# A sequence-mixing block in one kernel: the chunk steps of the blocks without output as one overlapping stream

## The diff under test

- The chunk steps of blocks 0 to 8 are laid into one stream in which block b starts at slot 12 b, so the last seven slots of a block lie beside the first seven of the next. A stage takes 12 slots: five beside the projections, seven beside the convolutions.
- In block 8, projections h and c and the z gate are reordered, the lanes run beside the stream's last block without output, and its own chunk steps start in the same stream.
- New waits protect the buffers now held longer (M, ktok, kT, v); the squares of k of block 8 go to `yn`.
- `final_x`, the final norm's two products on VectorE and the store, of all four token tiles of a block goes beside the next stage's `o_T` steps; three of four were in the FFN's last part. The last block is as before.
- `conv_m` takes its PSUM banks from pool "d" in all blocks.

```diff
@@
+            if t and b == nblk_pre:
+                return yn
             return M[0] if t and full(b) else attn
@@
-        def chunk_steps(b, skew):
+        def chunk_groups(b, skew):
             seq = [("base", b)] + [(s, b, lvl) for lvl in range(4, 7) for s in ("merge_y", "merge_t")]
             seq += [("st_p", b), ("st_v", b), ("st_s", b)] + ([("st_o", b)] if full(b) else [])
             out = []
             for slot in range(len(seq) + skew * 3):
...
+                at = [(slot - skew * c, c) for c in range(NT)]
+                out.append([(seq[i][0], b, c) + seq[i][2:] if 0 <= i < len(seq) else ("gap",) for i, c in at])
+            return out
+        PITCH = 12
+        stream = [[] for _ in range(PITCH * (nblk_pre + 1) + 19)]
+        for b_ in range(nblk_pre + 1):
+            for i_, g_ in enumerate(chunk_groups(b_, 3)):
+                stream[PITCH * b_ + i_] += [s for s in g_ if b_ == nblk_pre or s != ("gap",)]
+        def groups(b, first, last):
+            return sum(stream[PITCH * b + first:PITCH * b + last], [])
@@ def relay_steps
-            out = k[:2] + [("rows", b)] + [("decay", b, c) for c in range(NT)] + [("lane_in", b)]
-            return out, gap * 5 + [("lane", b, i) for i in range(5)] + [("lane_out", b), k[2], ("lane_T", b)] + gap + k[3:] + gap * 3
+            out = k[:1] + gap + [("rows", b)] + [("decay", b, c) for c in range(NT)] + [("lane_in", b)]
+            return out, gap * 2 + k[1:2] + gap * 2 + [("lane", b, i) for i in range(4)] + k[2:3] + [
+                ("lane", b, 4), ("lane_out", b)] + gap + k[3:] + [("lane_T", b)] + gap * 4
@@ def ffn_steps
-                out += [("ffn_down", b, 1, 2, tt)] + ([("final_x", b, tt - 1)] if tt else [])
+                out += [("ffn_down", b, 1, 2, tt)] + ([("final_x", b, tt - 1)] if tt and b == NB - 1 else [])
@@ def order
-                s3 = chunk_steps(b - 2, 3) if 2 <= b <= nblk_pre else []
-                n3 = len(s3) * 9 // 20
+                s3 = [groups(b - 2, 0, 5), groups(b - 2, 5, PITCH)] if 2 <= b <= nblk_pre else [[], []]
@@
-                    yield from weave(proj_kv(b), dec1, s3[:n3])
-                    yield from weave(rest[:4], lanes1, s3[n3:])
-                    yield from weave(weave(rest[4:10], prep + dec), chunk_steps(LP, 3), [("cast", i) for i in cast_of[b]])
-                    lanes, late = chunk_steps(b, 3)
-                    yield from weave(rest[10:], lanes)
-                    yield from norm_later(weave(late, nxt_n + nxt_T + proj_kv(b + 1)))
+                    yield from weave(proj_kv(b), dec1, s3[0])
+                    at = prep.index(("scal0", b))
+                    yield from weave(prep[:at], lanes1, s3[1])
+                    lanes = [("gap",)] * 4 + [("k_tok", b, 0)] + [("lane", b, i) for i in range(4)] + [("k_tok", b, 1), ("lane", b, 4)]
+                    lanes += [("lane_out", b), ("k_tok", b, 2), ("lane_T", b), ("gap",), ("k_tok", b, 3)] + [("gap",)] * 4
+                    yield from weave(rest[4:12] + rest[:4], prep[at:] + dec + lanes, groups(LP, 0, PITCH), [("cast", i) for i in cast_of[b]])
+                    yield from norm_later(weave(groups(b, 0, 8), rest[12:], nxt_n[:9]) + weave(
+                        groups(b, 8, 23) + [("gap",)] * 8, nxt_n[9:] + nxt_T + proj_kv(b + 1)))
@@
-                yield from ld + weave(proj_kv(b) if p > nblk_pre else [], [("o_T", p, c) for c in range(NT)] + late)
+                yield from ld + weave(proj_kv(b) if p > nblk_pre else [], weave(late, [("o_T", p, c) for c in range(NT)]))
@@
-                late = [("final_x", p, 3)]
+                late = [("final_x", p, tt) for tt in range(NT)]
@@ VectorE, decay
-                if c == 0 and 1 < b < nblk_pre:
-                    dve.wait_ge(*y_mm.at(b - 2, 3, 6))
+                if 1 < b <= nblk_pre:
+                    dve.wait_ge(*y_mm.at(b - 2, c, 6))
@@ ScalarE, conv_k, conv_v and k_tok
+                if t and h == 0 and 2 < b <= nblk_pre:
+                    act.wait_ge(*p_mm.at(b - 3, 3))
+                if c == 0 and 2 < b <= nblk_pre:
+                    act.wait_ge(*v_mm.at(b - 3, 3))
+                if 1 < b <= nblk_pre:
+                    act.wait_ge(*ds_mm.at(b - 2, c))
```

More of the change, by code:

```diff
@@ L345, in emit @@
                 plan_out(b - 1)
-            load(("z", b), win_src(G_Z), cast_a, lambda b=b: z_mm.at(b, 3))
+            if b > nblk_pre:
+                load(("z", b), win_src(G_Z), cast_a, lambda b=b: z_mm.at(b, 3))
             load(("h", b), win_src(G_H), cast_a, lambda b=b: h_mm.at(b, 3))
             load(("c", b), win_src(G_C), cast_a, lambda b=b: c_mm.at(b, 3))
+            if b == nblk_pre:
+                load(("z", b), win_src(G_Z), cast_a, lambda b=b: z_mm.at(b, 3))
             load(("b", b), win_src(G_B), cast_a, lambda b=b: gb_mm.at(b, 3))
@@ L375, in chunk_steps @@
             for slot in range(len(seq) + skew * 3):
[L376 to L384, removed]
-            lanes = [("gap",)] * 5 + [("lane", b, i) for i in range(5)] + [("lane_out", b), ("lane_T", b)] + [("gap",)] * 8
-            return lanes, out + [("gap",)] * 8
+                at = [(slot - skew * c, c) for c in range(NT)]
+                out.append([(seq[i][0], b, c) + seq[i][2:] if 0 <= i < len(seq) else ("gap",) for i, c in at])
+            return out
+        def chunk_steps(b, skew):
+            lanes = [("gap",)] * 5 + [("lane", b, i) for i in range(5)] + [("lane_out", b), ("lane_T", b)] + [("gap",)] * 8
+            return lanes, sum(chunk_groups(b, skew), []) + [("gap",)] * 8
+        PITCH = 12
[5 more added lines that the diff above has]
+            return sum(stream[PITCH * b + first:PITCH * b + last], [])
         def relay_steps(b):
@@ L407, in prep_steps @@
             gap = [("gap",)] * 2
+            if b == nblk_pre:
+                return out + [("sumsq", b)] + gap + [("scal1", b)] + gap + [("scal2", b)] + gap + [("scal3", b, 0), ("scal3", b, 1)] + gap, (
+                    [("rows", b)] + [(s, b, c) for c in range(NT) for s in ("decay", "attn")] + [("lane_in", b)])
             out += [("sumsq", b), k[0]] + gap + [("scal1", b), k[1]] + gap + [("scal2", b), k[2], ("scal3", b, 0), k[3], ("scal3", b, 1)] + gap
@@ L495, in order @@
                     n, nc_ = len(extra) * 9 // 20, len(casts) // 2
-                    A = weave(proj_kv(b) + rest, dec1, s3[:n3], extra[:n], casts[:nc_], nxt_n[:8])
+                    A = weave(proj_kv(b) + rest, dec1, s3[0], extra[:n], casts[:nc_], nxt_n[:8])
                     at = prep.index(("conv_v", b, 0))
-                    A += weave(weave(prep[:at], nxt_n[8:]) + weave(prep[at:], nxt_T), lanes1, s3[n3:], extra[n:], casts[nc_:])
+                    A += weave(weave(prep[:at], nxt_n[8:]) + weave(prep[at:], nxt_T), lanes1, s3[1], extra[n:], casts[nc_:])
                     for j in ada_of[b]:
@@ L829, in conv_m @@
             def conv_m(b, c):
-                t = take("n", ("cm", b, c), cm_act.at(b, c))
+                t = take("d", ("cm", b, c), cm_act.at(b, c))
                 if c == 0:
@@ L1608, in gate_y @@
                 if b == nblk_pre and c == 0:
-                    for n in range(NFOLD - 3, NFOLD):
-                        dve.wait_ge(*fold_out[n % 3].at(n))
+                    dve.wait_ge(*ss_mm.at(b))
                 if b > nblk_pre:
@@ L1735, in ksq @@
                     elif full(b):
-                        act.wait_ge(*y_mm.at(b - 2, 3, 6))
+                        for n in range(NFOLD - 3, NFOLD):
+                            act.wait_ge(*fold_out[n % 3].at(n))
                     else:
```

## The program it belongs to

```python
h = adaln(x, g_norm_mix, shift_m, scale_m)
gate_b, gate_c, h_conv, q, k, v, z, a, bt = split(h @ w_in)
ya = rms_norm(gate_b * causal_depthwise_conv(gate_c * h_conv))
q, k, v = split(silu(causal_depthwise_conv([q, k, v])))
# per chunk of 64 tokens (lower = strict part of k_beta k^T, decayed)
sol = triangular_solve(I + lower, [v * beta, k_beta * exp(g)])
v_new = u_c - w_c @ state
o_c = q_c @ state + attn_c @ v_new
state = state * exp(gl_c) + k_c^T @ v_new
yb = rms_norm(o) * silu(z)
x = x + gate_m * ([ya, yb] @ w_out)
x = x + gate_f * ((silu(gt) * up) @ w_down)     # gt, up = split(adaln(x) @ w_gate_up)
return adaln(x, g_norm_final, shift_o, scale_o)
```

## Where the time went without the edit

| | before |
|---|---|
| runs | 2601.67 and 2934.99 us, median 2768.33 |
| profiled execution, its own time | 2603.49 us |
| span of its slowest core (core 1) | 2602.3 us (the eight: 2579.2 to 2602.3) |
| TensorE matmul busy | 2290.1 us, 88% |
| VectorE, ScalarE, GpSimd busy | 1309.1, 990.8, 278.9 us |
| mean granted TensorE clock, core 1 | 0.947 |
| chain that ended last | TensorE 70%, VectorE 10%, DMA 7%, issue 6% |

### Its profile

The page is one execution under the profiler, slowest core; times in us unless marked ns, Lnnn a source line. Parts: engine busy times, 40 slices in busy tenths (PEclk is TensorE's granted clock), DMA queues, the critical chain, the costliest instruction groups (busy, mean ns, idle before and its releaser), DMA issues.

```text
span 2602.3 us, 49641 instructions; the slowest of 8 cores (2579.2 to 2602.3 us)
## 1 busy us (share of the span) xinstructions
PE 2290.1 (88%) x16120; PEld 1240.7 (48%) x16120; DVE 1309.1 (50%) x2779; ACT 990.8 (38%) x1677; POOL 278.9 (11%) x560
## 2 busy tenths in 40 slices
PE   2777777778768999999999999989999999999798
PEld 1345544545435544545454545545454544545343
DVE  1137776766566356345535634452555355355522
ACT  1455555544433522532252244225323522531321
POOL 2110000010021101110110011010101101110100
PEclk7888899888878999999999999999999999999999
DMA  9567875684662343635544462535445353634533
GB/s 212 171 143 184 202 194 127 149 203 122 79 130 88 101 148 114 203 104 164 166 127 147 128 195 75 181 120 172 134 154 178 91 165 114 203 94 141 185 113 128
DMA packets 395029, 380.33 MB, mean 146 GB/s; under 512 B 110704, under 2 KB 353648, under 8 KB 394784
## 3 DMA queue, kind: packets, MB, share of 16 engines
q1 hardware_dynamic: 372448, 355.77, 45.4%
q0 software_dynamic: 22336, 21.38, 6.2%
HBM read 364.42 MB, written 52.95 MB: 160 GB/s over the span
## 4 chain that ended last, share of the span: by engine, by line
PE 70%; DVE 10%; DMA 7%; issue 6%; ACT 2%; SPq 2%; POOL 1%; DVEq 1%; ACTq 0%; POOLq 0%
PE ps L624 33%; PE ps L898 10%; PE ps L630 4%; PE ps L869 4%; DMA ring<-w_ada 3%; PE ps L665 2%; PE ps L613 1%; PE ps L676 1%; PE ps L755 1%; PE ps L590 1%; DMA ring<-wout_bf 1%; DMA ring<-wgu_bf 1%; PE ps L773 1%; SPq L952 1%; DVE arena L1577 1%
## 5 line engine op out<-in xcount | busy, mean ns | idle before, releaser
L624 PE MATMUL ps<-arena,ring 128*128 128x512 bf16 x2816 | 630.9, 379 | 6.1 <-DMA ring<-wgu_bf 4.4
L624 PE MATMUL ps<-h1T,ring 128*128 128x512 bf16 (+1 forms) x1888 | 427.0, 376 | 3.2 <-DMA ring<-win_bf 2.3
L624 PEld LDWEIGHTS ps<-arena,ring 128*128 128x128 bf16 x2816 | 269.3, 98 | 306.4 <-issue 8.0
L898 PE MATMUL ps<-ring,arena 128*128 128x512 bf16 x1408 | 339.8, 391 | 0.0
L624 PEld LDWEIGHTS ps<-h1T,ring 128*128 128x128 bf16 x1888 | 176.5, 99 | 192.8 <-issue 18.4
L1860 ACT ACTIVATE arena<-ps 128x512 f32<-128x512 f32 x176 | 104.5, 598 | 423.4 <-PE ps L624 423.3
L1630 DVE TENSOR_TENSOR arena<-ps,arena 128x512 bf16<-128x512 f32 x176 | 121.6, 691 | 240.6 <-PE ps L624 224.9
L898 PEld LDWEIGHTS ps<-ring,arena 128*128 128x128 bf16 x1408 | 135.4, 100 | 144.6 <-issue 17.5
L1513 DVE TENSOR_TENSOR arena<-ps,cmb 128x512 bf16<-128x512 f32 x192 | 131.6, 686 | 81.6 <-PE ps L755 80.1
L1074 POOL TENSOR_TENSOR st<-st,prm 128x1 f32<-128x1 f32 (+2 forms) x192 | 163.8, 853 | 28.7 <-POOL st L1202 0.4
L1315 DVE CAST arena<-ps 128x512 bf16<-128x512 f32 (+1 forms) x82 | 55.8, 681 | 155.5 <-PE ps L624 155.5
(11 more groups left out here) (223 smaller groups left out, 3371.7 us busy)
## 6 DMA issues: line engine op xcount, KB each, us to landing
ring<-wgu_bf SPq DMA_DIRECT2D x80, 1024.0 KB, 7.2
ring<-win_bf SPq DMA_DIRECT2D x59, 1024.0 KB, 7.2
ring<-wdn_bf SPq DMA_DIRECT2D x32, 1024.0 KB, 6.4
xin<-x_own SPq DMA_DIRECT2D x48, 512.0 KB, 8.5
ring<-w_ada SPq DMA_DIRECT2D x40, 512.0 KB, 7.0
xin<-x_pre SPq DMA_DIRECT2D x32, 512.0 KB, 8.7
ring<-wout_bf SPq DMA_DIRECT2D x16, 1024.0 KB, 12.8
out<-arena SPq DMA_DIRECT2D x32, 512.0 KB, 3.1
```

The costliest lines, as they stand in the source:

```text
L624: mm = pe.matmul(t[:, 0:n], lhsT=wt[:, kc, j * P:(j + 1) * P], rhs=hT[:, kc, c0:TB], start=(kc == 0), stop=(kc == 7))
L898: mm = pe.matmul(psk(("fd", b, hf, tt))[:], lhsT=actT[:, J, tt * P:(tt + 1) * P], rhs=rtile(("d", b, hf, G))[:, j, :], start=(J == 0), sto ...
```

## Expected

TensorE was taken to bound the kernel, though not kept busy in the blocks without output. Terms of 60 + 20 + 3 = 83 us off 2602 gave 2519 us, 8 times in 10 between 2475 and 2570.

## Measured

The edit saved 1.8% of the run time.

The changed kernel takes 0.9821 of the time of the kernel before (95% interval 0.9804 to 0.9838), some 47 us less than the 2604.75 us of the kernel before. Its times lie between 2552.6 and 2563.6 us, runs left aside in which the cores of one die had a lower clock; with them the median is 2789 us, which says nothing of the change.

A forecast was written before the change was run, and what follows sets the result against it.

The forecast's parts named there:

- About 60 of the 148 idle us go: Blocks without output (195 to 845 us): with blocks overlapped, about 60 of some 148 us of TensorE idle time go.
- The 13.6 us among them: First output block: TensorE's 13.6 us wait for its lane results goes, counted within the 60 us of idle time.
- The clock, "20 us": Blocks without output: if granted clock rises from 0.89 to 0.93, about 500 us busy time shrink by 4%, 20 us.
- Final products one stage later: 0 to 5 us: Stages with output: the final products become VectorE work beside dense matmuls, worth 0 to 5 us, 3 in the sum.
- The other side: Transfers and buffer waits hold stream, gaps move, final products delay evictions at seven stage starts by 3 us: 2625 us.

## Afterwards

### Why the prediction was right in its range and wrong in its sum

The measured ratio of 0.9821 puts the changed kernel at about 2558 us. The forecast was 2519 us, between 2475 and 2570, faster by over 2% as the likeliest. The direction and the range held, the point did not: 47 us came where 83 us were summed up. "Within 2%" was given a chance of 0.22, and that is where the time fell.

That the range held is luck: 80 of the 83 us were to come from the stages up to the end of block 8, and these gave 16 to 21 us. Without the two gains in the stages with output, for which the sum had 3 us, the time would have been about 2584 us as an estimate (2604.75 less 21), outside the range.

**The cause of the gain.** It has three parts. The overlapping stream, with the new order of block 8, shortened the stages of blocks 2 to 8 from 422.7 to 404.3 us, and all up to block 9 by 21 us; this share is what is left, as the two other parts leave those stages as they are (403.9 and 405.7 us with one of them put back). The final norm's products, out of the FFN's last part, are worth 12 to 13 us: moved alone they brought 12 us, put back alone they cost 13 us. The banks of the short convolution are worth 13 us in six full stages, the cost when they alone were put back. The full stages as a whole gave 29 us (1407.0 to 1378.2), more than the stream did.

**"About 60 of the 148 idle us go."** This step failed, and it is the main reason why the sum was too large. Idle time from block 2 to 8 fell by 6 us (94.1 to 88.1), and from block 8 to 9 by nothing (50.0 to 49.9). The argument was that neighbours' products pay for an eviction once the slots hold several chunks. They do not pay for the place of an eviction in VectorE's queue. When 27.8 us of other VectorE work was taken out, these stages gave up 18.5 us; when the decay took its banks from the other pool, nothing. VectorE, at 72% busy, sets much of the pace there: TensorE's waits on ScalarE fell from 32.3 to 10.7 us, and its waits on VectorE rose from 52.9 to 72.2 us. The Trainium skill, in "DVE: scalar operands, raw-bit mode, write accounting and state across instructions", section "Flops that outlive an instruction", says that VectorE's queue is one in-order queue. The trace agrees: in a stage with output of the kernel before, the final products of 1.27 and 1.23 us ran ahead of the 0.69 us eviction for which TensorE stood 3.33 us.

**"The 13.6 us among them."** The long wait for the lanes of block 8 did go. But the stage from block 8 to 9 took 190.7 us after 188.2. In place of six gaps over 1.5 us (29 us) it has thirteen (35 us), and it holds 9 us more VectorE work (128.2 to 137.1), of which 6 us had stood in the stretch ahead. A share of that stretch's gain is thus work moved behind its end: together the two fell by 16 us (610.9 to 595.0).

**The clock, "20 us".** The rise came as forecast, the 20 us did not. On the slowest cores the granted clock rose from 0.88 to 0.91 between block 2 and 8, and from 0.84 to 0.88 in the stretch behind. Time at 1.2 GHz between block 2 and 8 fell from 107.5 to 71.7 us. But of these 35.8 us TensorE was busy in only 17 (76.7 to 59.8 us); in the others it stood idle, and there a lower clock costs nothing. With block 8 (35.0 to 32.5 us) that makes, as an estimate at half speed, 10 us. TensorE's busy time from block 2 to 9 agrees: 466.1 us before, 457.6 after. The term took the rise for all of 500 us of busy time. The Trainium skill, "TensorE: Matmul & The Clock Gate", section "A second HAM failure mode: psum-queue depth-cycling", tells of frequent short idle times between groups of matmuls at which the clock goes back and forth. In this case the gaps over 1.5 us became fewer (22 to 16) and the time at the lower clock fell by a third, while idle time fell by 6 us only; no run here shows what the shorter gaps do by themselves.

**"Final products one stage later: 0 to 5 us."** This step failed most plainly, in the other direction. It counted VectorE's work beside dense matmuls, and not which eviction stood behind it: the last chunk's `st_v` eviction, for which TensorE stood 3.3 us in every full stage. These waits, 23.3 us in seven stages, were to be seen in the trace of the kernel before. On the slowest core each of the six between 1000 and 2232 us came with 3.4 or 6.8 us at the lower clock, from its last microsecond or just behind it. The same order change then cost part of its gain again. With three steps fewer in the list that `weave` spreads over the FFN's last part, a wait for another eviction grew from 1.5 to 2.8 us a stage. Moving one tile instead of three, in the kernel before, took 32 us off and left the six full stages at 1372.4 us, under the changed kernel's 1378.2.

**The short convolution's banks from the other pool.** The sum had no term for it. It is worth 13 us of the full stages: 9 us of TensorE's idle time and the rest of its busy time. Some 5 us of the 9 are gaps of under 0.4 us, among them waits for a bank held by the decay's eviction; how the rest comes about was not shown.

**The other side.** The forecast's strongest case against itself came half true. Gaps did move rather than go, from ScalarE to VectorE, but not by what it named: the DMA share rose from 0.69 to 0.74 from block 2 to 8, waits for weights went from 5.0 to 3.0 us there, and of the new waits for buffers held longer the trace shows 5.2 us in four pieces, where VectorE's decay waits for a merge of the block two back.

### What to carry to other kernels

An engine that is three quarters busy can still set the pace, by what stands ahead of the one result for which the others wait: look at the queue just before the end of each long wait, and move that piece first. When lists are woven by their lengths, adding or removing steps moves every other step, so one piece moved can beat three. Count with a gap also what the clock loses after it, and test small parts of a change, such as a bank pool, by themselves: here the one that looked like a detail was worth as much as a named part.

### What the runs showed that was not expected

- With nearly the same VectorE work (682 and 680 us), six full stages took 1372.4 us with the final products of one tile moved and 1392.4 us with those of three: the place of two tiles' products, and what `weave` shifted with them, is worth 20 us.
- On the slowest core of the changed kernel a gap of 2.80 us stands in every full stage, and three of five such gaps were followed by 3.4 us at the lower clock. In the kernel with one tile moved, where the waits on VectorE there are 1.2 us at most but for one of 1.7 us, the median core spent 3.4 us at it in all six stages together.
- 27.8 us less work on VectorE, busy 72% of the time in blocks 2 to 8, took 18.5 us off there, and removed 24 us at the lower clock (71.7 to 47.8).
